# Delta net: blockwise transpose on VectorE, the second direction half a tile later, and all eight PSUM banks

## The diff under test

X is made from XT by a VectorE transpose, blockwise, for levels 2 to 32 (the matrix is then still block-diagonal); level 64 keeps TensorE's. Direction 0 is 9 of 18 steps ahead of direction 1 in all four generators. The ring has eight banks in this stage. The masked triangles are made by GpSimd. The product `w` and its drain are gone: `k S` is formed at level 4 (`dn_ks`), VectorE adds it, scaled, into `vb` at level 8, and `v` is then one product by XT. `kq` moves to level 2, its drain to level 4.

```diff
+    def transpose(self, out, in_):
+        return self.issue(lambda e: e.transpose(out, in_))
...
+    DN_LAG = 9
...
         gens = [tiles(0), tiles(1)]
+        for _ in range(self.DN_LAG):
+            next(gens[0])
         while gens:
... dn_pe
             for s in self.LEVELS[:-1]:
-                pe.wait_ge(*(on("dn_xt1", i) if s == 2 else on("dve_drain", ("dn_y", i, s // 2))))
-                halves(("dn_x", i, s), lambda r, c, o: pe.mm(o, XT[r, c], ident[r, r]))
-                yield
                 ct = self.tmp.at(("dn_ct", i, s))
-                pe.wait_ge(*on("act_drain", ("dn_x", i, s)))
+                pe.wait_ge(*on("dn_x", i, s))
                 pe.wait_ge(*on("dn_ct", i, s))
                 halves(("dn_u", i, s), lambda r, c, o: pe.mm(o, ct[r, c], X[r, c]))
+                if s == 2 and qt is not None:
+                    four(("dn_kq", i), lambda h, o: pe.mm(o, kt[:, h, :], qt[:, h, :]))
+                if s == 4:
+                    pe.wait_ge(*(on("dve_drain", ("dn_s", (d, n - 1))) if n else on("dn_state0")))
+                    four(("dn_ks", i), lambda h, o: pe.mm(o, kt[:, h, :], S_[d][:, h, :]))
                 yield
...
-            four(("dn_w", i), lambda h, o: pe.mm(o, w["kb"][:, h, :], w["XT"][:, h, :]))
-            yield
-            ap = self.psum(pe, ("dn_v", i))
...
-            for h in range(4):
-                o = ap[:, h * P:(h + 1) * P]
-                pe.mm(o, w["XT"][:, h, :], w["vb"][:, h, :], True, False)
-                last = pe.mm(o, w["wT"][:, h, :], S_[d][:, h, :], False, True)
-            last.then_inc(*done("psum_full", ("dn_v", i)))
+            pe.wait_ge(*on("dve_drain", ("dn_ks", i)))
+            four(("dn_v", i), lambda h, o: pe.mm(o, w["XT"][:, h, :], w["vb"][:, h, :]))
...
+        self.ring, self.ring_at = (0, 1, 2, 3, 4, 5, 6, 7), 0
         self.dn_tiles(steps)
+        self.ring, self.ring_at = (2, 3, 4, 5, 6, 7), 0
... dn_dve
-            v.tt(c4(XT), m4("ident64"), c4(XT), ALU.subtract).then_inc(*done("dn_xt1", i))
+            v.tt(c4(XT), m4("ident64"), c4(XT), ALU.subtract)
+            v.settle()
+            v.transpose(X, XT).then_inc(*done("dn_x", i, 2))
+            yield
             for s in self.LEVELS[:-1]:
-                v.tt(c4(tmp.at(("dn_ct", i, s))[:, 0:256]), c4(lt), m4(f"lev{d}_{s}"), ALU.mult).then_inc(*done("dn_ct", i, s))
+                if s == 4 and qt:
+                    v.wait_ge(*on("psum_full", ("dn_kq", i)))
+                    v.tt(fl(w["aq"]), self.bank(("dn_kq", i)), fl(w["lt"]), ALU.mult).then_inc(*done("dve_drain", ("dn_kq", i)))
+                if s == 8:
+                    use = ("dn_ks", i)
...
+                    for h in range(4):
+                        v.stt(w["vb"][:, h, :], self.bank(use)[:, h * P:(h + 1) * P], c[:, 2, h:h + 1], w["vb"][:, h, :], ALU.mult, ALU.add)
+                    v.last.then_inc(*done("dve_drain", use))
                 yield
+                use = ("dn_y", i, s)
+                v.wait_ge(*on("psum_full", use))
+                v.wait_ge(*on("dn_x", i, s))
+                v.tt(XT, XT, self.bank(use)[:, 0:256], ALU.subtract).then_inc(*done("dve_drain", use))
+                if s < 32:
+                    v.wait_ge(*on("dve_drain", use))
+                    v.transpose(X, XT).then_inc(*done("dn_x", i, 2 * s))
                 yield
... dn_pool
+            def triangle(s):
...
+                g.wait_ge(*on("dve_drain", ("dn_bb", i)))
+                g.tt(c4(tmp.at(("dn_ct", i, s))[:, 0:256]), c4(lt), m4(f"lev{d}_{s}", 64), ALU.mult).then_inc(*done("dn_ct", i, s))
```

More of the change, by code:

```diff
@@ L2518, in steps @@
             four(("dn_bb", i), lambda h, o: pe.mm(o, gb[:, t, b0 + h:b0 + h + 1].to_broadcast([P, P]), ident))
-            if qt is not None:
-                four(("dn_kq", i), lambda h, o: pe.mm(o, kt[:, h, :], qt[:, h, :]))
             yield
             for s in self.LEVELS[:-1]:
-                pe.wait_ge(*(on("dn_xt1", i) if s == 2 else on("dve_drain", ("dn_y", i, s // 2))))
-                halves(("dn_x", i, s), lambda r, c, o: pe.mm(o, XT[r, c], ident[r, r]))
-                yield
                 ct = self.tmp.at(("dn_ct", i, s))
-                pe.wait_ge(*on("act_drain", ("dn_x", i, s)))
+                pe.wait_ge(*on("dn_x", i, s))
                 pe.wait_ge(*on("dn_ct", i, s))
                 halves(("dn_u", i, s), lambda r, c, o: pe.mm(o, ct[r, c], X[r, c]))
+                if s == 2 and qt is not None:
[3 more added lines that the diff above has]
+                    four(("dn_ks", i), lambda h, o: pe.mm(o, kt[:, h, :], S_[d][:, h, :]))
                 yield
@@ L2557, in steps @@
             pe.wait_ge(*on("dve_drain", ("dn_y", i, 64)))
-            pe.wait_ge(*on("dn_kb", i))
-            four(("dn_w", i), lambda h, o: pe.mm(o, w["kb"][:, h, :], w["XT"][:, h, :]))
-            yield
-            ap = self.psum(pe, ("dn_v", i))
[L2562 to L2567, removed]
-            for h in range(4):
-                o = ap[:, h * P:(h + 1) * P]
-                pe.mm(o, w["XT"][:, h, :], w["vb"][:, h, :], True, False)
-                last = pe.mm(o, w["wT"][:, h, :], S_[d][:, h, :], False, True)
-            last.then_inc(*done("psum_full", ("dn_v", i)))
+            pe.wait_ge(*on("dve_drain", ("dn_ks", i)))
+            four(("dn_v", i), lambda h, o: pe.mm(o, w["XT"][:, h, :], w["vb"][:, h, :]))
             yield
@@ L2577, in steps @@
                 pe.wait_ge(*on("dn_aq", i))
-                pe.wait_ge(*on("dn_qe", i))
                 for h in range(4):
@@ L2604, in dn_dve @@
         S_ = [t[:, :].rearrange("p (h j) -> p h j", h=4) for t in (self.rms, self.rstd)]
-        gb, dn, tmp = self.gb, self.dn, self.tmp
+        gb, dn = self.gb, self.dn
         v.memset(S_[0], 0.0)
         v.memset(S_[1], 0.0).then_inc(*done("dn_state0"))
-        tmp.restart()
         fl = lambda ap: ap.rearrange("p h j -> p (h j)")
@@ L2616, in steps @@
             qt = t >= 2
-            _, XT, lt, off = self.dn_halves(d)
+            X, XT, lt, off = self.dn_halves(d)
             one, two = self.half(d), self.half(1 - d)
@@ L2626, in steps @@
             v.wait_ge(*on("act_drain", ("dn_d", i)))
-            if qt:
-                v.wait_ge(*on("psum_full", ("dn_kq", i)))
-                v.tt(fl(w["aq"]), self.bank(("dn_kq", i)), fl(w["lt"]), ALU.mult).then_inc(*done("dve_drain", ("dn_kq", i)))
             v.wait_ge(*on("psum_full", ("dn_kk", i)))
-            if qt:
-                v.wait_ge(*on("dve_drain", ("dn_kq", i)))
-            v.tt(fl(w["lt"]), self.bank(("dn_kk", i)), fl(w["lt"]), ALU.mult).then_inc(*done("dve_drain", ("dn_kk", i)))
+            v.tt(fl(w["aq"]), self.bank(("dn_kk", i)), fl(w["lt"]), ALU.mult).then_inc(*done("dve_drain", ("dn_kk", i)))
             v.wait_ge(*on("dve_drain", ("dn_kk", i)))
@@ L2637, in steps @@
             for r in (one, two):
-                v.tt(c4(lt)[r, :, :], beta[r, :, r], w["lt"][r, :, r], ALU.mult)
-            v.tt(c4(off), beta[one, :, two], w["lt"][one, :, two], ALU.mult).then_inc(*done("dve_drain", ("dn_bb", i)))
-            yield
+                v.tt(c4(lt)[r, :, :], beta[r, :, r], w["aq"][r, :, r], ALU.mult)
+            v.tt(c4(off), beta[one, :, two], w["aq"][one, :, two], ALU.mult).then_inc(*done("dve_drain", ("dn_bb", i)))
             v.wait_ge(*on("dve_drain", ("dn_bb", i)))
@@ L2643, in steps @@
             v.settle()
-            v.tt(c4(XT), m4("ident64"), c4(XT), ALU.subtract).then_inc(*done("dn_xt1", i))
+            v.tt(c4(XT), m4("ident64"), c4(XT), ALU.subtract)
+            v.settle()
+            v.transpose(X, XT).then_inc(*done("dn_x", i, 2))
+            yield
             for s in self.LEVELS[:-1]:
-                free = tmp.take(("dn_ct", i, s))
-                if free:
-                    v.wait_ge(*on(*free))
-                v.tt(c4(tmp.at(("dn_ct", i, s))[:, 0:256]), c4(lt), m4(f"lev{d}_{s}"), ALU.mult).then_inc(*done("dn_ct", i, s))
-                tmp.free_on(("dn_ct", i, s), "psum_full", ("dn_u", i, s))
-                yield
+                if s == 4 and qt:
[4 more added lines that the diff above has]
+                    v.wait_ge(*on("psum_full", use))
+                    v.wait_ge(*on("dn_vb", i))
+                    v.wait_ge(*on("dn_beta", i))
+                    for h in range(4):
+                        v.stt(w["vb"][:, h, :], self.bank(use)[:, h * P:(h + 1) * P], c[:, 2, h:h + 1], w["vb"][:, h, :], ALU.mult, ALU.add)
+                    v.last.then_inc(*done("dve_drain", use))
+                yield
+                use = ("dn_y", i, s)
+                v.wait_ge(*on("psum_full", use))
+                v.wait_ge(*on("dn_x", i, s))
[3 more added lines that the diff above has]
+                    v.transpose(X, XT).then_inc(*done("dn_x", i, 2 * s))
                 yield
[L2653 to L2656, removed]
+            v.wait_ge(*on("dn_ct", i, 32))
             v.memset(w["XT"][two, :, one], 0.0).then_inc(*done("dn_xt_zero", i))
```

(55 more changed lines are left out.)

## The program it belongs to

```python
def gated_delta_chunked(q, k, v, g, beta, s0):
    ...
    decay = jnp.where(incl, jnp.exp(jnp.where(incl, diff, 0.0)), 0.0)
    kb = k * beta[..., None]
    vb = v * beta[..., None]
    lmat = jnp.where(strict, jnp.einsum('bhncd,bhnsd->bhncs', kb, k) * decay, 0.0)
    rhs = jnp.concatenate([vb, kb * jnp.exp(gc)[..., None]], axis=-1)
    sol = lax.linalg.triangular_solve(lmat, rhs, left_side=True, lower=True, unit_diagonal=True)
    u, w = sol[..., :dv], sol[..., dv:]
    aqk = jnp.einsum('bhncd,bhnsd->bhncs', q, k) * decay

    def step(s, inp):
        qi, ki, ui, wi, gi, ai = inp
        v_new = ui - jnp.einsum('bhck,bhkv->bhcv', wi, s)
        o = jnp.einsum('bhck,bhkv->bhcv', qi * jnp.exp(gi)[..., None], s) + jnp.einsum('bhcs,bhsv->bhcv', ai, v_new)
        glast = gi[..., -1]
        s = s * jnp.exp(glast)[..., None, None] + jnp.einsum('bhck,bhcv->bhkv', ki * jnp.exp(glast[..., None] - gi)[..., None], v_new)
        return s, o
```

## The kernel as it stood

| what | before |
|---|---|
| median of 3 runs (3396.24 to 3406.37) | 3401.57 us |
| the profiled execution, its time / its span | 3411.1 us / 3409.3 us |
| mean granted TensorE clock, share of full speed | 0.956 |
| PE / DVE / ACT / POOL busy, whole span | 92% / 54% / 34% / 7% |
| delta-net tiles in the trace, first product to last state update | 2598.6 to 2885.9 us |
| in 2640 to 2680 us: PE, DVE, ACT, POOL busy of 40 us | 36.40, 18.39, 15.56, 7.22 us |
| in 2720 to 2760 us: the same | 34.66, 17.43, 9.92, 13.14 us |
| DVE TENSOR_TENSOR tmp<-x_tiles,dn_consts, 128x256, mean of 60 | 0.419 us |
| DVE TENSOR_TENSOR x_tiles<-x_tiles,dn_consts, 128x256, x12: min, median, max | 0.416, 0.422, 1.301 us |
| POOL TENSOR_TENSOR 128x512 from consts and gates | 1.041 us |

### One profiled run, no edit

One profiled execution on the slowest core, in us unless ns is written; L12 is line 12 of the kernel. 1 busy time (PEld: TensorE's weight loads), 2 busy tenths in 40 slices (PEclk: granted clock), 3 DMA queues, 4 the chain that ended last, 5 costly groups with the idle time before them and its releaser, 6 DMA issues.

```text
span 3409.3 us, 40555 instructions
## 1 busy us (share of the span) xinstructions
PE 3138.5 (92%) x16806; PEld 2469.9 (72%) x16806; DVE 1850.6 (54%) x2620; ACT 1175.7 (34%) x1803; POOL 222.6 (7%) x195
## 2 busy tenths in 40 slices
PE   7999998899999899999888999979988888978996
PEld 5787866678777588886456888777656887767774
DVE  5645566455554443443756757352654444458874
ACT  4323334333333222223443222243544323333332
POOL 2000100100010100000100000100001221000001
PEclk9999998999999999999889999999988999989998
DMA  3333322232333123232003545232110000323321
GB/s 131 118 114 107 105 82 69 82 124 89 116 112 116 56 87 99 87 105 90 1 31 130 180 160 184 88 131 69 53 50 20 2 2 2 111 99 119 119 96 74
DMA packets 87038, 307.59 MB, mean 90 GB/s; under 512 B 8743, under 2 KB 22567, under 8 KB 84680
## 3 DMA queue, kind: packets, MB, share of 16 engines
q1 hardware_dynamic: 86856, 305.01, 26.3%
HBM read 290.29 MB, written 14.68 MB: 89 GB/s over the span
## 4 chain that ended last, share of the span: by engine, by line
PE 79%; DVE 13%; ACT 5%; issue 2%; POOL 0%; DMA 0%; DVEq 0%; POOLq 0%; ACTq 0%; SPq 0%
PE bank L324 78%; DVE w_lo L333 2%; PE bank L327 1%; DVE x_tiles L333 1%; DVE hy_U L333 1%; ACT w_hi L330 1%; DVE a_hy_root L347 1%; DVE rstd L347 1%; ACT L330 1%; DVE rms L347 0%; DVE hy_T L333 0%; DVE hy_x L341 0%; DVE a_hy_taps L333 0%; DVE hy_q_lo L333 0%; DVE x_tiles L341 0%
## 5 line engine op out<-in xcount | busy, mean ns | idle before, releaser
L324 PE MATMUL bank<-h_lo,w_hi 128*128 128x512 f32 x2504 | 1026.5, 410 | 108.4 <-DVE w_lo L333 80.0
L324 PE MATMUL bank<-h_hi,w_hi 128*128 128x512 f32 x2504 | 1006.9, 402 | 0.0
L324 PE MATMUL bank<-h_hi,w_lo 128*128 128x512 f32 x2504 | 1006.2, 402 | 0.0
L333 DVE TENSOR_TENSOR w_lo<-w_raw,w_hi 128x1024 fp32r<-128x1024 f32 (+1 forms) x426 | 554.1, 1309 | 243.8 <-ACT w_hi L330 235.6
L324 PEld LDWEIGHTS bank<-h_lo,w_hi 128*128 128x128 f32 x2504 | 481.3, 192 | 278.6 <-issue 102.7
L324 PEld LDWEIGHTS bank<-h_hi,w_lo 128*128 128x128 f32 x2504 | 480.2, 192 | 118.2
L324 PEld LDWEIGHTS bank<-h_hi,w_hi 128*128 128x128 f32 x2504 | 481.2, 192 | 114.3 <-issue 3.4
L330 ACT ACTIVATE w_hi<-w_raw 128x1024 fp32r<-128x1024 f32 (+1 forms) x426 | 458.8, 1093 | 213.9 <-PE bank L324 143.5
L333 DVE TENSOR_TENSOR tmp<-bank,rstd 128x512 f32<-128x512 f32 x96 | 66.2, 690 | 312.5 <-PE bank L324 312.5
L333 POOL TENSOR_TENSOR rms<-rms,square 128x512 f32<-128x512 f32 x63 | 86.9, 1379 | 1677.0 <-ACT square L330 1676.3
L330 ACT ACTIVATE x_tiles<-bank 128x256 f32<-128x256 f32 (+2 forms) x204 | 90.9, 446 | 204.8 <-PE bank L324 200.6
(11 more groups left out here) (380 smaller groups left out, 4247.5 us busy)
## 6 DMA issues: line engine op xcount, KB each, us to landing
w_raw<-in_ffn_gate SPq DMA_DIRECT2D x88, 512.0 KB, 4.3
w_raw<-in_ffn_up SPq DMA_DIRECT2D x88, 512.0 KB, 3.4
w_raw<-in_ffn_down SPq DMA_DIRECT2D x64, 704.0 KB, 4.1
w_raw<-in_dft_f SPq DMA_DIRECT2D x24, 512.0 KB, 3.4
w_raw<-in_e_mod SPq DMA_DIRECT2D x24, 512.0 KB, 3.6
w_raw<-in_o_mod SPq DMA_DIRECT2D x24, 512.0 KB, 3.5
w_raw<-in_e_na SPq DMA_DIRECT2D x20, 512.0 KB, 3.2
w_raw<-in_e_dn SPq DMA_DIRECT2D x20, 512.0 KB, 3.3
```

The costliest lines, as they stand in the source:

```text
L324: return self.issue(lambda e: e.matmul(out, lhs, rhs, start=start, stop=stop, **kw))
L333: return self.issue(lambda e: e.tensor_tensor(out, a, b, op))
```

## Forecast, written ahead of the run

Shared steps, each the longer of TensorE's work and a direction's chain, gave 215 us; lone ends added 16 and 15: 246 against 287, 41 less. With GpSimd waits 36 were taken off: 3365 us, range 3346 to 3386.

## On the chip

Run time went up by 0.55%.

| | before | after |
|---|---|---|
| median | 3400.34 us (4 runs) | 3419.34 us (4 runs) |
| ratio of after to before, 95% interval | | 1.0055 [1.0037, 1.0072] |
| span of the profiled execution | 3409.3 us | 3419.1 us |
| the delta-net tiles in the trace | 2598.6 to 2885.9, 287.3 us | 2596.5 to 2895.2, 298.7 us |
| TensorE busy in them | 256.5 us | 245.2 us |

The kernel became slower: 19 us by the medians. In the two traces the stage of the change is 11.4 us longer. The stretch from its end to the first product of the next projection is 2.0 us longer (15.45 to 17.44 us). The profiled execution of before was itself 11 us above its median (3411.1), so the traces show less than the medians do; the rest is not placed.

The account below looks back on a forecast made before the run.

Parts of the forecast that it names:

- a stage of 246 us: Delta-net stage after the change: 215 us of shared steps plus 16 and 15 at the ends, 246 against 287 us.
- some waiting for GpSimd: Delta-net stage: GpSimd's new masks sometimes hold VectorE up, a few us in all, so 36 us off instead of 41.
- The 18 paired steps of a tile: Shared delta-net steps: 20.4 us per half tile, 40.7 a tile pair, about 36.5 a context pair; 215 us in all.
- the 0.90 taken from two like steps in a row: TensorE's product for w, between two starts of such a step: 0.90 us a tile, 11 us saved by dropping it.
- the lone ends: Nine steps with one direction alone at either end of the delta-net stage: they add 16 and 15 us.
- One direction's levels were to fill the other's set-up: Between tiles, where TensorE stands 4.70 us for VectorE's drains: the half-tile shift lets the other direction's levels fill it.
- estimated at 0.45: VectorE transpose in each direction's level: 0.45 us from the subtraction, in a chain of 2.8 us a level.
- 46 were forecast: TensorE's own work in the delta-net stage: falls by about 46 us, from about 229 to 184.
- The named way to a slower kernel, slow transposes: 32-bit VectorE transposes take some 2 us, or wait that long for GpSimd: 3417 us; chance of slower 0.03.

## Looking back

### Why the prediction was wrong

The prediction was 3365 us, with a chance of 0.93 for faster, from a stage of 246 us (251 with some waiting for GpSimd). The kernel took 3419.3 against 3400.3 us, and the stage 298.7.

**The main cause: the half-tile shift costs 37.6 us of stage, 15 to 23 of them through TensorE's clock and the rest, 15 to 22, through the order of the steps.** With the shift taken back alone (both directions in step), and everything else of the change kept, the stage is 261.1 us and the kernel takes 3375.7 us, faster than before. With the shift kept and TensorE's gaps filled by products that nobody reads, the stage goes from 298.7 to 270.4 us, at a clock of 1.00, and the kernel to 3386.8 us. Filled without the shift the stage goes from 261.1 to 255.5 us, still with 16.6 us at 1.2 GHz; without these it would be about 247 us (an estimate: half of that time off). So the clock costs 28 to 30 us with the shift and 6 to 14 without it. With its gaps filled even the shifted kernel is faster than the one before, so it is the clock that turned a small gain into a loss, and the order that kept the gain small.

**The step that failed first: every step was priced at TensorE's full speed.** The kernel before already stood at a mean granted clock of 0.92 in this stage, 44 of 287 us at 1.2 GHz: after the set-up wait of each of the six tile pairs (2.51 or 4.70 us), and twice where TensorE had waited for no longer than 0.59 us. The prediction did not ask what two shorter waits, and two stretches with one direction alone, would do. In the kernel after the clock fell at ten of the eleven waits of 2.65 us in the shared stretch, for 3.4 us or more each, and stood at 0.65 and 0.60 in the lone stretches, where TensorE waits 0.48 us for ScalarE and 1.00 us for VectorE between steps. The mean was 0.85, with 92 us at 1.2 GHz. That is 28.3 of the 52.7 us by which the stage missed 246. The Trainium skill (TensorE: Matmul & The Clock Gate, Part 1: The HAM clock gate) says that the array's clock is gated to half unless it has been busy lately, so that activity gives it back; the runs agree, as more work on TensorE made the stage 28.3 us shorter and the kernel 32.6 us faster (medians of two sets of runs).

**The second: the steps that both directions share were added up too short.** The 18 paired steps of a tile, each the longer of TensorE's work and a chain, were put at 215 us for five and a half tile pairs. At full clock, with the gaps filled, they took 234.0 us, 19 more of the 52.7. Two parts can be read. A 128-wide step between 64-wide products holds TensorE 1.09 us, not the 0.90 taken from two like steps in a row. And a VectorE subtraction in the set-up, 0.424 us in the kernel before, took 0.828 beside GpSimd's new mask product, in every tile. How the 19 us divide was not tried.

**The third: the lone ends.** Put at 16 and 15 us, they took 19.4 and 17.0 at nearly full clock (0.93 and 1.00, gaps filled), the last 5.4 of the 52.7, and 22.4 and 21.5 as they ran.

**What was thought of the shift itself was wrong.** One direction's levels were to fill the other's set-up. But the wait in the set-up is VectorE's, VectorE runs in the order of the steps, and the other direction's drain stood behind the burst: TensorE's wait did not go, it came twice (2 x 2.65 us in place of 4.70), where in step it is 1.46 and 1.94. And the shift did not shorten the shared steps: at full clock a tile pair of the sequence took 42.5 us in step, and 44.4 shifted with gaps filled. Unfilled, a shifted pair took 45.2 us at 0.96, which is at least 43.4 at full clock, so one or two us of every pair are the shift's. Its two lone ends, 36.4 us with gaps filled, stand where half a pair in step, 21 us, would do: 15 us more. Other distances than half a tile were not tried.

**What was right.** The transpose of a 128x256 tile takes 0.445 us (estimated at 0.45). Less work on TensorE pays once the directions are in step: the stage is 26.2 us shorter than before, at the same mean clock of 0.92, and TensorE's busy time in it fell by 38.4 us, where 46 were forecast. How the 26.2 us divide among the transposes, the missing product, GpSimd's masks and the two more banks was not tried. That the stage in step would be about 247 us at full clock, near the forecast 246, does not bear the sum out, which was made for the shifted kernel. The named way to a slower kernel, slow transposes, was not what happened; that its 3417 us lies near the measured 3419.3 is chance. With the transpose put back on TensorE under the shift the kernel took 3414.3 us, no more than with it on VectorE: with TensorE waiting and its clock low (0.85 without these products, 0.93 with them), taking 35 us of work from it brought nothing.

### What to carry to other kernels

When a change takes work off TensorE or spreads its waits, read the granted clock by stretches and price the steps after each wait at the level found there. Unread products in the gaps show what the clock costs, if the trace of that run is read too: whether the clock is full then, and whether the fillers outlast the gap and hold work up. Compare like tile pairs that both stand at full clock. A shift between two streams hides a wait only if every engine's order lets the other stream pass: look for the in-order engine that serves both. Count the lone ends (here 36.4 of 270.4 us with gaps filled), and time each part of a combined change by itself: one line of this one hid a gain of 28 us.

### What the runs showed of the hardware

- In one tile pair of the kernel after, a wait of TensorE of 2.65 us ended at 2718.11; the granted clock was 1.00 until 2719, 0.50 from 2720 to 2726 and 1.00 again from 2727. The next such wait was followed by a shorter low stretch, 2743 to 2747. With the directions in step, waits of 1.46 and 1.94 us that ended 3.7 us apart left it at 1.00 in one pair (2724.71 and 2728.42), and in the next pair the same two (2767.14 and 2770.85) were followed by 0.50 from 2772 to 2775.
- The clock also fell without a long wait. In the kernel before, TensorE was busy for 0.60 of the microsecond from 2720 and 0.81 of the next, its longest wait was 0.59 us, and the granted clock was 0.50 from 2721 until 2727.6. The eight 64-wide records at its start took 1.11 us; in the next pair, at 1.00, the same ones behind the same wait took 0.67:

```profile
2721.19 1.11 PE L324 MATMUL bank<-x_tiles 64*64 64x64 f32 x8 [0.59 <-ACT x_tiles L330]
...
2773.44 0.67 PE L324 MATMUL bank<-x_tiles 64*64 64x64 f32 x8 [0.59 <-ACT x_tiles L330]
```

- In the kernel after, the stretch where direction 0 runs alone has gaps of 0.48 and 1.00 us in each level. From 2608.9 to its end the clock did not come back: 1.12 us for sixteen 64-wide records, where 0.68 is usual:

```profile
2614.09 1.12 PE L324 MATMUL bank<-x_tiles,tmp 64*64 64x64 f32 x16 [1.00 <-DVE x_tiles L360]
2615.69 1.12 PE L324 MATMUL bank<-x_tiles 64*64 64x64 f32 x16 [0.48 <-ACT x_tiles L330]
2617.80 1.12 PE L324 MATMUL bank<-x_tiles,tmp 64*64 64x64 f32 x16 [1.00 <-DVE x_tiles L360]
```

- A change of the product's shape costs time, about 0.19 us for the way to 128-wide products and back. In the kernel after with filled gaps, at 2.4 GHz, each of these 128-wide steps holds back the 64-wide one behind it for 1.08 to 1.09 us:

```profile
2718.01 1.16 PE L324 MATMUL bank<-dn_q,dn_k 128*128 128x128 f32 x8
2719.09 1.15 PE L324 MATMUL bank<-x_tiles 64*64 64x64 f32 x32
...
2721.86 1.16 PE L324 MATMUL bank<-rms,dn_k 128*128 128x128 f32 x8
2722.95 0.97 PE L324 MATMUL bank<-x_tiles 64*64 64x64 f32 x24
...
2725.53 1.16 PE L324 MATMUL bank<-dn_vb,x_tiles 128*128 128x128 f32 x8
2726.62 0.68 PE L324 MATMUL bank<-x_tiles 64*64 64x64 f32 x16
```

  The Trainium skill (TensorEngine Tiling (Array Packing), Key Properties) says that a change of the tiling mode drains TensorE; 1.09 us here, against 0.90 between two like steps of the kernel before, agrees with that.
- A VectorE operation waits for GpSimd when both read SBUF. In the kernel after, VectorE's multiply from two SBUF tiles took 0.425 us when it started ahead of GpSimd's mask product, and the subtraction right behind it, which started after GpSimd's, took 0.828 in all twelve tiles; in the kernel before, without a GpSimd mask product beside it, it took 0.424 in all twelve. The Trainium skill (SBUF — State Buffer, Who interferes with whom) says that such a VectorE operation with both inputs in SBUF contends with GpSimd's reads; the trace agrees.
